# A hybrid decoder layer: P transposed by DMAs in place of TensorE, with two buffers for P and three for its transposes

**Trace summary.** The page is one execution under the profiler, slowest core; times in us unless marked ns, Lnnn a source line. Parts: engine busy times, 40 slices in busy tenths (PEclk is TensorE's granted clock), DMA queues, the critical chain, the costliest instruction groups (busy, mean ns, idle before and its releaser), DMA issues.

```text
span 1837.7 us, 29485 instructions; the slowest of 8 cores (1835.2 to 1837.7 us)
## 1 busy us (share of the span) xinstructions
PE 1797.2 (98%) x10384; PEld 943.7 (51%) x10384; DVE 717.9 (39%) x1854; ACT 450.3 (25%) x1124; POOL 164.4 (9%) x191
## 2 busy tenths in 40 slices
PE   5999999999999999999999999999999999999997
PEld 2466654554545545555444444455555556544443
DVE  0000376766766764444212212122222222236666
ACT  0111254555545542111111111111111111004321
POOL 3000000000000000000000000000000000004432
PEclk9999999999999999999999999999999999999999
DMA  9940626302303302322345544447444444476733
GB/s 148 170 72 1 95 40 103 47 8 41 47 1 47 47 2 47 50 35 35 58 70 83 84 75 69 76 75 113 70 69 70 69 69 70 109 155 196 229 126 115
DMA packets 41276, 141.76 MB, mean 77 GB/s; under 512 B 5872, under 2 KB 9456, under 8 KB 38128
## 3 DMA queue, kind: packets, MB, share of 16 engines
q0 software_dynamic: 27440, 97.36, 33.9%
q1 hardware_dynamic: 13696, 42.51, 8.0%
HBM read 218.72 MB, written 22.42 MB: 131 GB/s over the span
## 4 chain that ended last, share of the span: by engine, by line
PE 90%; DVE 3%; issue 3%; ACT 2%; DMA 1%; DVEq 0%; POOL 0%; ACTq 0%; POOLq 0%
PE ps L453 26%; PE ps L442 20%; PE ps L348 14%; PE ps L461 13%; PE ps L481 13%; PE ps L358 2%; ACT SCR L512 2%; DMA RING<-w 1%; DVE SCR L655 1%; PE ps L402 1%; PE ps L415 1%; PE ps L320 1%; PE ps L375 1%; DVE SCR L700 0%; DVE SCR L640 0%
## 5 line engine op out<-in xcount | busy, mean ns | idle before, releaser
L442 PE MATMUL ps<-XT,RING 128*128 128x512 bf16 (+2 forms) x2560 | 494.2, 347 | 0.0
L453 PE MATMUL ps<-XT,RING 128*128 128x512 bf16 (+2 forms) x2560 | 483.7, 347 | 0.0
L453 PEld LDWEIGHTS ps<-XT,RING 128*128 128x128 bf16 x2560 | 250.5, 98 | 220.1
L442 PEld LDWEIGHTS ps<-XT,RING 128*128 128x128 bf16 x2560 | 241.8, 98 | 208.9 <-issue 11.9
L720 DVE SCALAR_TENSOR_TENSOR SCR<-SCR,ps 128x512 f32<-128x512 f32 (+2 forms) x80 | 48.6, 608 | 481.4 <-PE ps L461 481.4
L781 POOL DMA_DIRECT2D RING<-w x140 | 74.6, 540 | 1267.5 <-PE ps L442 544.5
L512 ACT ACTIVATE SCR<-SCR,nm 128x257 f32<-128x257 f32 (+1 forms) x272 | 134.1, 495 | 169.1 <-DVE nm L640 158.8
L348 PE MATMUL ps<-XT,RING 128*128 128x512 bf16 (+2 forms) x768 | 147.2, 354 | 20.0 <-DMA RING<-w 14.0
L570 ACT ACTIVATE SCR<-ps 128x512 f32<-128x512 f32 (+2 forms) x80 | 42.7, 534 | 426.1 <-PE ps L453 426.1
L461 PE MATMUL ps<-YC,RING 128*128 128x512 bf16 (+2 forms) x640 | 130.7, 347 | 0.0
L461 PE MATMUL ps<-QA,RING 128*128 128x512 bf16 (+2 forms) x640 | 130.7, 347 | 0.0
(11 more groups left out here) (125 smaller groups left out, 1371.8 us busy)
## 6 DMA issues: line engine op xcount, KB each, us to landing
RING<-w POOLq DMA_DIRECT2D x140, 512.0 KB, 7.0
y<-RING SPq DMA_DIRECT2D x16, 1024.0 KB, 4.6
XT<-x SPq DMA_DIRECT2D x18, 512.0 KB, 6.9
XT<-xt POOLq DMA_DIRECT2D x8, 512.0 KB, 24.1
YC<-w POOLq DMA_DIRECT2D x8, 512.0 KB, 43.1
YC<-x SPq DMA_DIRECT2D x16, 256.0 KB, 6.9
QA<-x SPq DMA_DIRECT2D x16, 256.0 KB, 7.0
XT<-wo POOLq DMA_DIRECT2D x2, 2048.0 KB, 28.7
```

What stands on the lines that cost most here:

```text
L442: ins = e.matmul(bank(b)[:, 0:w], lhsT=slot(i)[:, kc, :], rhs=xcut(n)[:, kc, :], start=kc == 0, stop=kc == 15)
L453: ins = e.matmul(bank(b)[:, 0:w], lhsT=slot(i)[:, kc, :], rhs=xcut(n)[:, kc, :], start=kc == 0, stop=kc == 15)
```

**Starting point.**

| | before |
|---|---|
| time, median of 3 runs | 1839.15 us (1838.52 to 1839.39) |
| profiled execution, time | 1839.2 us |
| its span (slowest core) | 1837.7 us |
| TensorE matmul busy | 1797.2 us, 98% of the span |
| VectorE busy | 717.9 us, 39% |
| ScalarE busy | 450.3 us, 25% |
| GpSimd busy | 164.4 us, 9% |
| TensorE in the chain that ended last | 90% |
| transposes of P on TensorE | 528, 40.6 us busy |
| copies of the transposes by ScalarE | 68, 67.0 us busy |
| granted TensorE clock, all cores | 0.998 of full speed |

**Task.**

```python
def sink_window_attend(q, k, v, delta, valid, sinks):
    s = jnp.einsum('...qkgd,...skd->...kgqs', q.astype(jnp.float32), k.astype(jnp.float32)) * (HEAD_DIM ** -0.5)
    s = s - alibi_slopes()[:, :, None, None] * delta
    s = jnp.where(valid, s, NEG)
    sink = sinks.astype(jnp.float32).reshape(N_KV_HEADS, GROUP)[:, :, None, None]
    m = jnp.maximum(jnp.max(s, axis=-1, keepdims=True), sink)
    p = jnp.exp(s - m)
    denom = jnp.sum(p, axis=-1, keepdims=True) + jnp.exp(sink - m)
    o = jnp.einsum('...kgqs,...skd->...qkgd', p / denom, v.astype(jnp.float32))
    return o.astype(q.dtype)

def hybrid_layer(x, conv_prev, attend_fn, w_in, conv_w, w_conv_out, w_attn_out, w_out, ln_g, ln_b):
    proj = jnp.einsum('bld,de->ble', x, w_in)
    gb, gc, h, z_c, q, k, v, z_a, gate_c, gate_a = jnp.split(proj, SPLIT_OFFSETS, axis=-1)
    conv_out, conv_state = short_conv(gc * h, conv_prev, conv_w)
    y_c = jax.nn.silu(z_c) * gb * conv_out
    ...
    o, k_state, v_state = attend_fn(q, k, v)
    y_a = jax.nn.silu(z_a) * o
    merged = (jax.nn.sigmoid(gate_c) * jnp.einsum('blc,cd->bld', y_c, w_conv_out)
              + jax.nn.sigmoid(gate_a) * jnp.einsum('bla,ad->bld', y_a, w_attn_out))
    out = jnp.einsum('bld,de->ble', merged, w_out)
    y = layer_norm(ALPHA * x + out, ln_g, ln_b)
```

**Modification.** The transposes leave TensorE and ScalarE. SyncE issues one DMA transpose for each unit (128 x 1024 bf16, 256 KB, from SBUF to SBUF) when VectorE has written the unit's P. P has two buffers in place of one, its transposes three in place of two. The list takes one step of a unit after part 0 of every stretch and after part 2 of all stretches but the last, 72 places in all, and P times V stands ahead of the scores there. The weight loads of the ring's numbers 12 to 39 are issued in quarters of 128 KB, spaced by waits on the progress of the convolution. The two copies of the caches from HBM to HBM, issued before after the eighth unit, now stand behind the last unit's transpose. The cache tiles and the scaled queries of the new tokens lie elsewhere in the same buffer, and the identity matrix is gone.

```diff
@@ -60,15 +60,13 @@
                     w += [("cu", c, n)]
                 if part == 3:
                     w += [("ce", c, n)]
-                k = g // 2
-                if g % 2 == 0:
-                    w += [("n", unit(k - 1))] if unit(k - 1) else []
-                    w += [("s", unit(k))] if unit(k) else []
-                    w += [("pv", unit(k - 3))] if unit(k - 3) else []
-                else:
-                    w += [("pt", unit(k - 1))] if unit(k - 1) else []
-                g += 1
-    assert (g // 2) - 3 >= nu
+
+                if part == 0 or part == 2 and n < 4:
+                    w += [("n", unit(g - 1)), ("pt", unit(g - 1))] if unit(g - 1) else []
+                    w += [("pv", unit(g - 3))] if unit(g - 3) else []
+                    w += [("s", unit(g))] if unit(g) else []
+                    g += 1
+    assert g - 3 >= nu
     w += [("z", b, n) for b in range(8) for n in range(NCUT)]
     w += [("d", e, n) for half in HALVES for e in range(16) for n in half]
     w += [("e", t, nb) for t in range(8) for nb in range(2)]
@@ -163,15 +161,20 @@
         ycT = YC[:, :].rearrange("p (k t) -> p k t", k=8)
         wq = YC[:, 0:8 * 2048].rearrange("p (b k j) -> p b k j", b=8, k=16)
         kout = YC[:, 16384:17408].bitcast(F32).rearrange("p (j t) -> p j t", j=2)
-        kcT = YC[:, 8704:12800].rearrange("p (j s t) -> p j s t", j=2, s=NSEQ)
-        vc = YC[:, 12800:16896].rearrange("p (s e) -> p s e", s=NSEQ)
-        qs = YC[:, 6528:7552].rearrange("p (j s r t) -> p j s r t", j=2, s=NSEQ, r=4)
-        qsf = YC[:, 6528:7552].rearrange("p (j c) -> p j c", j=2)
+        kcT = YC[:, 4352:8448].rearrange("p (j s t) -> p j s t", j=2, s=NSEQ)
+        vc = YC[:, 8704:12800].rearrange("p (s e) -> p s e", s=NSEQ)
+        qs = YC[:, 13056:14080].rearrange("p (j s r t) -> p j s r t", j=2, s=NSEQ, r=4)
+        qsf = YC[:, 13056:14080].rearrange("p (j c) -> p j c", j=2)
         kT = KV[:, 0:2 * NTOK].rearrange("p (j t) -> p j t", j=2)
         vT = KV[:, 2 * NTOK:].rearrange("p (t e) -> p t e", t=17)
         tbuf = [SCR[:, 0:1040].rearrange("p (i s) -> p i s", i=4), SCR[:, 1040:2080].rearrange("p (i s) -> p i s", i=4)]
-        Pn = SCR[:, 2080:2592].bitcast(BF16).rearrange("p (i s) -> p i s", i=4)
-        PTs = [SCR[:, 2592 + 512 * i:3104 + 512 * i].bitcast(BF16).rearrange("p (a b s) -> p a b s", a=2, b=2) for i in range(2)]
+        PTs = [b_.rearrange("p (c s) -> p c s", c=8) for b_ in (SCR[:, 2592:3104].bitcast(BF16), SCR[:, 3104:3616].bitcast(BF16), PT2[:, :])]
+
+        def Pn(u):
+
+            odd = YC[:, 15232:16256] if UN[u] < 8 else TABS[:, :]
+            return (odd if UN[u] % 2 else SCR[:, 2080:2592].bitcast(BF16)).rearrange("p (i s) -> p i s", i=4)
+
         ubuf2 = [SCR[:, 3616 + 514 * i:4130 + 514 * i] for i in range(2)]
         ubuf = [b_[:, 2:514] for b_ in ubuf2]
         gcs = SCR[:, 4644:5156]
@@ -265,8 +268,11 @@
         RINGLOADS += [(100 + i, None, 0) for i in range(4)]
         R_CONV, R_Z, R_D, R_WO = 4, 36, (44, 92), 140
 
+
+        QUARTERED = range(12, 40)
+
         def ring_ready(e, i):
-            e.wait_ge(d_w[i % NRING], 16 * (i // NRING + 1))
+            e.wait_ge(d_w[i % NRING], 16 * sum(4 if k in QUARTERED else 1 for k in range(i % NRING, i + 1, NRING)))
 
 
         QV, q_cnt = {}, [0, 0]
@@ -390,23 +395,13 @@
                                     ins = e.matmul(bank(BS[half])[32 * sl:32 * sl + 32, si * 256:si * 256 + 128], lhsT=qsf[hs, j, s0:s0 + 32],
                                                    rhs=kcT[hs, j, 4 * sq + sl, :], start=True, stop=True, tile_position=(64 * half, 32 * sl))
                     ins.then_inc(p_s, 1)
-                elif kind == "pt":
-                    u = it[1]
-                    b = take(BPT, (a_pt, o_))
-                    e.wait_ge(d_id, 48)
-                    e.wait_ge(v_n, 4 * ORD[("n", u)])
-                    for half in range(2):
-                        for blk in range(1 if u[0] == 0 else 0, 2):
-                            for ri in range(2):
-                                c0 = ((half * 2 + blk) * 2 + ri) * 128
-                                ins = e.transpose(bankb(b)[:, c0:c0 + 128], Pn[:, half * 2 + ri, blk * 128:(blk + 1) * 128], identb[:])
-                    ins.then_inc(p_pt, 1)
                 elif kind == "pv":
                     u = it[1]
                     t, j, h_ = u
                     b = take(BPV, (a_pv, o_))
-                    P = PTs[UN[u] % 2]
-                    e.wait_ge(a_pt, ORD[("pt", u)])
+
+                    P = PTs[UN[u] % 3].rearrange("p (a r b) s -> p a b r s", a=2, r=2)
+                    e.wait_ge(d_pt[UN[u] % 3], 16 * (UN[u] // 3 + 1))
                     e.wait_ge(a_v, ORD[("v", t)])
                     if t < 16:
                         for blk in range(1 if t == 0 else 0, 2):
@@ -426,7 +421,7 @@
                                     g = 2 * j + half
                                     hs = slice(half * 64, half * 64 + 64)
                                     c0 = si * 128 + sl * 32
-                                    ins = e.matmul(bank(b)[hs, c0:c0 + 32], lhsT=vc[:, 4 * (2 * h_ + si) + sl, g * 64:(g + 1) * 64], rhs=P[:, half, 0, c0:c0 + 32],
+                                    ins = e.matmul(bank(b)[hs, c0:c0 + 32], lhsT=vc[:, 4 * (2 * h_ + si) + sl, g * 64:(g + 1) * 64], rhs=P[:, half, 0, si, 32 * sl:32 * sl + 32],
                                                    start=False, stop=si == 1 and sl == 3, tile_position=(0, half * 64))
                     ins.then_inc(p_pv, 1)
                 elif kind == "c":
@@ -511,15 +506,6 @@
                         e.wait_ge(v_t, 4 * (o_ - 1) + i + 1)
                         e.activation(out=tbuf[k][:, i, lo:257], in_=tbuf[k][:, i, lo:257], func=AF.Exp, scale=-1.0, bias=nm[:, k, i:i + 1],
                                      accum_out=den[:, k, i:i + 1]).then_inc(a_e, 1)
-                elif kind == "pt":
-                    u = it[1]
-                    P = PTs[UN[u] % 2]
-                    e.wait_ge(p_pt, o_)
-                    if o_ > 2:
-                        e.wait_ge(p_pv, o_ - 2)
-                    src = bankb(BPT).rearrange("p (a b s) -> p a b s", a=2, b=2)
-                    b0 = 1 if u[0] == 0 else 0
-                    e.activation(out=P[:, :, b0:2, :], in_=src[:, :, b0:2, :], func=AF.Copy, bias=0.0, scale=1.0).then_inc(a_pt, 1)
                 elif kind == "pv":
                     u = it[1]
                     t, j, h_ = u
@@ -625,8 +611,12 @@
                         e.wait_ge(d_const, 16 * 5)
                         e.tensor_scalar(out=nsnk[:], in0=nsnk[:], scalar1=-1.0, scalar2=None, op0=ALU.mult).then_inc(v_neg, 1)
                         e.tensor_scalar(out=nsnks[:], in0=nsnks[:], scalar1=-1.0, scalar2=None, op0=ALU.mult).then_inc(v_neg, 1)
-                        e.wait_ge(v_neg, 2)
-                        e.wait_ge(d_id, 48)
+                        e.memset(Pn(UNITS[0]), 0.0).then_inc(v_neg, 1)
+                        e.wait_ge(p_q, 8 * NCUT)
+                        e.wait_ge(d_ko, 16)
+                        e.memset(Pn(UNITS[1]), 0.0).then_inc(v_neg, 1)
+                        e.wait_ge(v_neg, 4)
+                        e.wait_ge(d_tab, 32)
                     if o_ > 2:
                         e.wait_ge(v_n, 4 * (o_ - 2))
                     sk = nsnk[:, (2 * j + h_) * 4:(2 * j + h_) * 4 + 4] if t < 16 else nsnks[:, 4 * j:4 * j + 4]
@@ -649,10 +639,10 @@
                     e.wait_ge(a_e, 4 * o_)
                     e.reciprocal(out=rden[:, k, :], in_=den[:, k, :]).then_inc(v_rd, 1)
                     e.wait_ge(v_rd, o_)
-                    if o_ > 1:
-                        e.wait_ge(p_pt, o_ - 1)
+                    if o_ > 2:
+                        e.wait_ge(d_pt[(UN[u] - 2) % 3], 16 * ((UN[u] - 2) // 3 + 1))
                     for i in range(4):
-                        e.tensor_scalar(out=Pn[:, i, lo:256], in0=tbuf[k][:, i, lo:256], scalar1=rden[:, k, i:i + 1], scalar2=None,
+                        e.tensor_scalar(out=Pn(u)[:, i, lo:256], in0=tbuf[k][:, i, lo:256], scalar1=rden[:, k, i:i + 1], scalar2=None,
                                         op0=ALU.mult).then_inc(v_n, 1)
                 elif kind == "cu":
                     c, n = it[1:]
@@ -803,17 +793,27 @@
             for n in range(2, NCUT):
                 o, w = CUTS[n]
                 e.dma_start(out=XT[:, 16 * o:16 * (o + w)], in_=xt_d[:, 16 * o:16 * (o + w)]).then_inc(d_x[n], 16)
-            e.dma_start(out=identb[:], in_=id_d[:, :]).then_inc(d_id, 16)
-            e.dma_start(out=negd[:], in_=dp_d[:, :]).then_inc(d_id, 16)
-            e.dma_start(out=tabs, in_=ds_d.rearrange("p (a s) -> p a s", a=4)).then_inc(d_id, 16)
+            e.dma_start(out=negd[:], in_=dp_d[:, :]).then_inc(d_tab, 16)
+            e.dma_start(out=tabs, in_=ds_d.rearrange("p (a s) -> p a s", a=4)).then_inc(d_tab, 16)
             for i in range(4, 8):
                 ring_load(i)
 
```

(41 more changed lines are left out.)

**Outcome.** Change in run time: -1.4%.

| | before | after |
|---|---|---|
| time of the compared runs | 1838.52 to 1839.39 us | 1811.48 and 1813.19 us |
| ratio, 95% interval | | 0.9856 [0.9834, 0.9877] |
| profiled execution, slowest core's span | 1837.7 us | 1809.7 us |
| VectorE, ScalarE busy | 717.9, 450.3 us | 720.4, 393.5 us |

Two further runs of the kernel after (1942.52 and 2161.6 us), one with the old places (2115.9 us) and one with whole loads (1964.07 us) had the granted clock of one die at 0.82 to 0.93 and are left out of all comparisons; with them the plain median of the four runs of the kernel after is 1877.86 us.

A forecast was written before the change was run, and what follows sets the result against it. TensorE was taken to bound the kernel where the change acts. From 1839.15 us, 36.7 us saved (29.7 of transposes, 7 of waits) and 1.5 us added for late transposes gave 1804 us, range 1798 to 1822 us.

The forecast's parts named there:

- 29.7 us of transposes: Convolution stage, TensorE: eight transposes of a unit hold it 0.45 us; 28.8 us plus about 0.9 us go.
- the new places, with one unit in place of two in the 256-column stretches: Narrow stretches, where units come too fast for VectorE: one unit there in place of two saves 7 of 8.9 us.
- a DMA transpose lands in some 3.5 us: The 68 DMA transposes, beside the path: 256 KB want about 3.5 us by bytes, a 512 KB load landing in 7.0 us.
- another 2 us behind a quarter load: DMA transposes: a queued quarter load ahead of one adds about 2 us to its landing.
- a slack of 8 to 12 us: From P's writing to P times V: some 8 to 12 us for a transpose to land, little to spare at 384 columns.
- this 1.5 us for late transposes: DMA transposes landing late, with little to spare at 384 columns: 1.5 us added to the time.
- The feared way to end slower: Each DMA transpose outlasts a place: at 9 us against 7.2 us, 122 us come in, about 1926 us; slower 0.10.
- the copies of the caches, moved behind the last transpose: The cache copies move to a stretch where the ring runs far ahead; no size given.

**Why the time came out as it did.**

The main cause of the measured gain is that TensorE, the bound of the stage, no longer does the transposes; the size of the gain was cut by one wait, of up to 12.1 us, for the very first DMA transpose. With the new places alone and the transposes left on TensorE the kernel took 1832.33 us, against 1838.87 us before. With everything changed and four weight loads moved away from the first transpose it took 1799.2 us. So, taken in this order, the places give 6.5 us and the DMA transposes, with their buffers and the quartered loads, 33.1 us once nothing stands in their way; 29.7 us of transposes and the 3.0 us of waits that the places left make 32.7 us of that. As the change was made it took 1811.48 and 1813.19 us, 12.3 to 14.0 us more than that.

Point by point:

- The forecast said that eight transposes hold TensorE for 0.45 us and that 68 units give 29.7 us. This was right. TensorE's busy time fell by 29.1 us, and a unit's place went from 8.13 to 7.68 us.
- It said that the new places, with one unit in place of two in the 256-column stretches, save 7 of 8.9 us of waits for VectorE and ScalarE. The mechanism was right and the size a little low: the kernel had 10.8 us of waits in this stage, of which 1.2 us at its end stay, and 9.6 us went. The places alone brought 6.5 us; the last 3.0 us, waits of TensorE's transposes for P, went with the transposes. With the transposes by DMA and a unit's step again after parts 0 and 2 of every stretch, TensorE waited 11.4 to 11.8 us for VectorE, and the kernel took 1824.93 to 1827.67 us.
- It said that a DMA transpose lands in some 3.5 us and another 2 us behind a quarter load, within a slack of 8 to 12 us, and put 1.5 us on the time for late ones. The size of a usual transpose was right (3.1 us at the median), and on the slowest core 67 of the 68 caused no wait of TensorE. The Trainium skill ("Advanced Engine Details and Errata", "X-Bar Transpose (TRN2)") says that transpose DMAs are as fast as regular ones. The trace bears this out roughly: 256 KB transposed took 3.1 us, a weight load of 128 KB as long, and one plain store of 256 KB 2.1 us.
- The term that was mis-sized is this 1.5 us for late transposes. The forecast reasoned from the median of all 140 weight loads (7.0 us) and one queued quarter load, and gave no working for the 1.5 us. It left out the start of the stage, where 4 MB of cache and weight loads are issued within 4 us just ahead of the first transpose. That one took 24.3 to 27.8 us to land on four cores, and TensorE waited 8.6 to 12.1 us for it there. On the slowest the next 32 matmuls also ran at a granted clock of 0.80 and took 8.33 us instead of 7.01 us. With the 2 MB of weight loads issued later, the first transpose took 8.3 to 12.1 us and the wait was gone on all cores: the late transposes cost 12.3 to 14.0 us, not 1.5 us.
- The errors partly cancelled: 39.3 us removed (29.7 and 9.6 us) where 36.7 us were forecast, and 12 to 14 us added where 1.5 us were forecast. The forecast of 1804 us was 7.5 to 9.2 us too low.
- The feared way to end slower, transposes that each last longer than a unit's place of 7.7 us, did not come. The Trainium skill ("VectorE: DVE Perf Modes", "The three transpose paths") gives 1309 ns for one 128x128 block by DMA, and eight in a row would make 10.5 us, an estimate; a transpose of eight blocks landed here in 3.1 us, so they did not take 1309 ns each, one after the other.
- The forecast said that the copies of the caches, moved behind the last transpose, would disturb nothing. No wait of TensorE stands there in the kernel after. What they would have cost in their old place was not tried.
- The weight loads in quarters, which the forecast had a transpose wait behind for 2 us, made no difference to the time: with whole loads the kernel took 1808.4 to 1813.42 us.

What stays open is why the first transpose took 24.3 to 27.8 us on four cores and 16.2 to 17.4 us on the others. It was not always the same cores: with the whole loads, cores 1, 2, 5 and 7 waited 6.2 to 9.2 us, and cores 0, 3, 4 and 6 at most 2.6 us. In both traces it was one core of each pair of neighbours (0 and 1, 2 and 3, and so on); with the old places cores 0, 2, 4, 6 and 7 waited 7.0 to 11.1 us. This hints at something that the two cores of a pair share, which no run here shows. What the second buffer for P and the third for its transposes bring by themselves was not measured either.

**What to carry to other kernels.**

Work moved from the bounding engine to DMAs brings its full time only where each transfer lands within its slack, and the slack has to be checked at the first use as well as in the steady state: look at what the other queues have issued and not yet landed. Bulk loads that are needed only much later should be held back behind the first small urgent transfer; here one added wait before four loads was worth 12.3 to 14.0 us. How densely work is woven in is a change of its own: where another engine is the bound of a stretch, thinning out its units there paid some 14 us with the transposes moved, and 6.5 us, together with a new order of the steps, without.

**What the runs showed of the hardware.**

- A DMA transpose of 128 x 1024 bf16 from SBUF to SBUF landed in 3.0 us at the least and 3.1 us at the median, and held SyncE's sequencer for 1.22 us. With 4 MB of other loads just issued on another queue the first took 16.2 to 17.4 us on four cores and 24.3 to 27.8 us on the other four, and on the slowest core the next held the sequencer for 11.3 us. With 2 MB just issued the first took 8.3 to 12.1 us.
- A transpose on one queue was held up by plain loads on another: from 218 to 238 us the DMA share of the core was 1.23 with the first 256 KB transpose on its way, and the last of the loads landed with it near 238 us.
- TensorE's granted clock fell from 1.00 to 0.72 in the 12 us in which it stood still and was 0.80 in the 9 us after, between its levels of 1.2 and 2.4 GHz on average; it was 1.00 again from 247 us.
